# Three weight buffers per expert stream in layer 0 only, two in layer 1, with layer 1's residual left in SBUF

### Which function is being tuned?

```python
def reference(...):
    for l in range(DEPTH):                      # DEPTH = 2
        need_ctx = l < DEPTH - 1
        ...                                     # four mixing branches, merged; xs = xs + ...
        hl2 = modulate(rmsnorm(xs, norm2_g[l]), mod_l[3], mod_l[4])
        if need_ctx:
            ...
            f = hier_moe(jnp.concatenate([hc2.reshape(-1, d), hl2.reshape(-1, d)], axis=0), *moe_args)
            ...
        else:
            f_lat = hier_moe(hl2.reshape(-1, d), *moe_args)
        xs = xs + mod_l[5] * f_lat.reshape(b, n, d)
    return rmsnorm(xs, final_norm_g)

def hier_moe(h, w_group, b_group, w_router, b_router, w_gate, w_up, w_down):
    ...                                         # top-1 of 4 groups, then top-2 of its 8 experts
    def expert_block(args):
        xblk, e = args
        return (jax.nn.silu(xblk @ w_gate[e]) * (xblk @ w_up[e])) @ w_down[e]
    ...                                         # results weighted by the gates and added per token
```

### Which lines change?

`AHEAD`, the number of streams and of buffer sets, was 3 in both layers and is now `(3, 2)` by layer; the tables, loops and semaphore counts take `m = AHEAD[L]`. In layer 1 two experts are loaded ahead instead of three, and expert 2 is the first of the loop's loads. As no weights lie over `XT` in layer 1, the store of the residual, its load and the wait for that load are gone there. The gathers still run three blocks ahead, over two row buffers: that of block 2 waits until block 0's rows are turned.

```diff
-AHEAD = 3
-MAXBLK = 26 * AHEAD
+AHEAD = (3, 2)
+MAXBLK = 78
...
         def sync_experts_ahead(sp, L):
+            m = AHEAD[L]
             if L == 0:
                 sp.wait_ge(sig("ada_used"), KT * GROUPS)
-            for x in range(AHEAD):
+            for x in range(m):
                 if x == 1:
                     sp.wait_ge(sig("out_projected"), 8 * L + 8)
                 if x == 2:
...
         def sync_moe(sp, L):
+            m = AHEAD[L]
             sp.wait_ge(sig("experts_listed"), L + 1)
-            n = sp.value_load(listed[0:1, 5 * E:5 * E + 1], min_val=1, max_val=E - AHEAD)
+            n = sp.value_load(listed[0:1, 5 * E:5 * E + 1], min_val=1, max_val=E - m)
             with sp.Fori(0, n) as i:
...
-                    sp.wait_ge(lk(f"{name}_loaded", L), 16 * i + 16 * AHEAD)
+                    sp.wait_ge(lk(f"{name}_loaded", L), 16 * i + 16 * m)
...
         def tensor_moe(pe, L):
+            m = AHEAD[L]
...
             with pe.Fori(0, n) as i:
-                for h in range(AHEAD):
-                    b = AHEAD * i + h
+                for h in range(m):
+                    b = m * i + h
...
         def pool_moe(pool, L):
+            m = AHEAD[L]
...
-            for b in range(AHEAD):
-                gather(gidx[:, b:b + 1], b)
+            for b in range(3):
+                if b == m:
+                    pool.wait_ge(lk("rows_turned", L), 1)
+                gather(gidx[:, b:b + 1], b % m)
...
-                    pool.wait_ge(lk("rows_turned", L), b + 1)
+                    pool.wait_ge(lk("rows_turned", L), b + 4 - m)
                     pool.sem_inc(sig("steps"), 1)
-                    gather(gi[:, h:h + 1], h)
+                    gather(gi[:, h:h + 1], (h + 3) % m)
...
             weigh(g0 // 2)
-            dve.wait_ge(sig("residual_moved"), 32 * L + 32)
+            if AHEAD[L] == 3:
+                dve.wait_ge(sig("residual_moved"), 32 * L + 32)
...
                 sync_experts_ahead(sp, L)
                 sync_moe(sp, L)
+                if AHEAD[L] < 3:
+                    continue
                 sp.wait_ge(sig("tensor_ended_stage"), met(L, "experts"))
                 sp.dma_start(XT[:, :, lo(L):], kept[L]).then_inc(sig("residual_moved"), 16)
```

More of the change, by code:

```diff
@@ L173, in backbone @@
         sidx = sb("sidx", [P, NBT], I32)
-        gi = sb("gi", [P, AHEAD], I32)
-        si = sb("si", [P, AHEAD], I32)
+        gi = sb("gi", [P, max(AHEAD)], I32)
+        si = sb("si", [P, max(AHEAD)], I32)
         pend = sb("pend", [P, 4, 32])
@@ L1632, in first_hot, with turn_of @@
                 dve.drain()
-            def third_of(out, val):
-                dve.tensor_scalar(out, val, 1.0 / 3, -1.0 / 3, ALU.mult, ALU.add)
+            def turn_of(out, val):
+                dve.tensor_scalar(out, val, 1.0 / m, -(m - 1) / (2.0 * m), ALU.mult, ALU.add)
                 dve.drain()
@@ L1642, in third_of @@
                 dve.drain()
-                dve.scalar_tensor_tensor(out, out, -3.0, val, ALU.mult, ALU.add)
+                dve.scalar_tensor_tensor(out, out, -float(m), val, ALU.mult, ALU.add)
                 dve.drain()
@@ L1712, in vector_router @@
             uses, turn, late = (wk(1500 + 32 * i, 32) for i in range(3))
-            mine = [wk(1600 + 32 * i, 32) for i in range(AHEAD)]
-            ends = [wk(1700 + 32 * i, 32) for i in range(AHEAD)]
-            dve.tensor_scalar(uses, iota32, float(AHEAD), None, ALU.is_lt)
+            mine = [wk(1600 + 32 * i, 32) for i in range(m)]
+            ends = [wk(1700 + 32 * i, 32) for i in range(m)]
+            dve.tensor_scalar(uses, iota32, float(m), None, ALU.is_lt)
             dve.drain()
@@ L1724, in vector_router @@
             dve.drain()
-            third_of(turn, late)
-            for i in range(AHEAD):
+            turn_of(turn, late)
+            for i in range(m):
                 dve.scalar_tensor_tensor(mine[i], turn, float(i), nb, ALU.is_equal, ALU.mult)
             dve.drain()
-            for i in range(AHEAD):
+            for i in range(m):
                 dve.tensor_tensor_scan(ends[i], mine[i], mine[i], 0.0, ALU.add, ALU.bypass)
@@ L1735, in vector_router @@
             dve.tensor_tensor(rounds, ends[0][:, 31:32], ends[1][:, 31:32], ALU.max)
-            for i in range(AHEAD):
+            for i in range(m):
                 dve.scalar_tensor_tensor(mine[i], turn, float(i), ends[i], ALU.is_equal, ALU.mult)
             dve.drain()
-            dve.tensor_tensor(rounds, rounds, ends[2][:, 31:32], ALU.max)
+            if m == 3:
+                dve.tensor_tensor(rounds, rounds, ends[2][:, 31:32], ALU.max)
+                dve.tensor_tensor(mine[2], mine[2], nb, ALU.subtract)
+            else:
+                dve.tensor_tensor(mine[1], mine[1], nb, ALU.subtract)
+                dve.drain()
             dve.tensor_tensor(mine[0], mine[0], mine[1], ALU.add)
-            dve.tensor_tensor(mine[2], mine[2], nb, ALU.subtract)
             dve.drain()
-            dve.tensor_tensor(mine[0], mine[0], mine[2], ALU.add)
-            dve.drain()
-            dve.scalar_tensor_tensor(first, mine[0], float(AHEAD), turn, ALU.mult, ALU.add)
+            if m == 3:
+                dve.tensor_tensor(mine[0], mine[0], mine[2], ALU.add)
+                dve.drain()
+            dve.scalar_tensor_tensor(first, mine[0], float(m), turn, ALU.mult, ALU.add)
             dve.tensor_scalar(ends[0], uses, -1024.0, 1024.0, ALU.mult, ALU.add)
@@ L1748, in vector_router @@
             dve.tensor_tensor(late, ends[0], first, ALU.add)
-            dve.tensor_scalar(blk, blk, float(AHEAD), None, ALU.mult)
+            dve.tensor_scalar(blk, blk, float(m), None, ALU.mult)
             dve.drain()
@@ L1817, in vector_router @@
             dve.tensor_copy(tab[0:1, :], tf[0:1, :])
-            third_of(far_, nth(1))
+            turn_of(far_, nth(1))
             dve.tensor_scalar(last_, far_, 1.5, None, ALU.is_gt)
-            dve.tensor_scalar(lf[0:1, 5 * E:5 * E + 1], lf[0:1, 5 * E:5 * E + 1], -float(AHEAD), 1.0, ALU.add, ALU.max)
+            dve.tensor_scalar(lf[0:1, 5 * E:5 * E + 1], lf[0:1, 5 * E:5 * E + 1], -float(m), 1.0, ALU.add, ALU.max)
             for j in range(3):
@@ L1825, in vector_router @@
             dve.drain()
-            for j in range(3):
+            for j in range(3 if m == 3 else 0):
                 a0, a1, a2 = (PLACE[buf][j] for buf in range(3))
@@ L1851, in pairs @@
             e.wait_ge(sig("experts_listed"), L + 1)
-            return e.value_load(tab[0:1, NBT:NBT + 1], min_val=1, max_val=MAXBLK // AHEAD)
+            return e.value_load(tab[0:1, NBT:NBT + 1], min_val=1, max_val=MAXBLK // AHEAD[L])
         def lk(name, L):
@@ L1885, in sync_moe @@
         def sync_moe(sp, L):
+            m = AHEAD[L]
             sp.wait_ge(sig("experts_listed"), L + 1)
-            n = sp.value_load(listed[0:1, 5 * E:5 * E + 1], min_val=1, max_val=E - AHEAD)
+            n = sp.value_load(listed[0:1, 5 * E:5 * E + 1], min_val=1, max_val=E - m)
             with sp.Fori(0, n) as i:
-                at = lambda c, lo_, hi: sp.value_load(listed[0:1, bass.ds(i + (E * c + AHEAD), 1)], min_val=lo_,
+                at = lambda c, lo_, hi: sp.value_load(listed[0:1, bass.ds(i + (E * c + m), 1)], min_val=lo_,
                                                       max_val=hi)
@@ L1906, in sync_moe @@
             for name in names:
-                sp.wait_ge(lk(f"{name}_loaded", L), 16 * n + 16 * AHEAD)
+                sp.wait_ge(lk(f"{name}_loaded", L), 16 * n + 16 * m)
                 sp.sem_inc(sig("steps"), 1)
         def tensor_moe(pe, L):
+            m = AHEAD[L]
             n = pairs(pe, L)
@@ L1920, in tensor_moe @@
             with pe.Fori(0, n) as i:
-                for h in range(AHEAD):
-                    b = AHEAD * i + h
-                    loads = pe.value_load(tab[0:1, bass.ds(AHEAD * i + h, 1)], min_val=16, max_val=16 * E)
+                for h in range(m):
+                    b = m * i + h
+                    loads = pe.value_load(tab[0:1, bass.ds(m * i + h, 1)], min_val=16, max_val=16 * E)
                     pe.wait_ge(lk("turned_out", L), b + 1)
@@ L1937, in tensor_moe @@
                     last.then_inc(lk("hidden_turned", L), 1)
-                    turn_rows(16 * i + 16 * (1 + (h + 1) // AHEAD), (h + 1) % AHEAD)
+                    turn_rows(16 * i + 16 * (1 + (h + 1) // m), (h + 1) % m)
                     pe.wait_ge(lk("hidden_out", L), b + 1)
@@ L1959, in scalar_moe @@
             with act.Fori(0, n) as i:
-                for h in range(AHEAD):
-                    b = AHEAD * i + h
-                    act.wait_ge(lk("gate_up", L), 2 * b + (2 * AHEAD + 1))
+                for h in range(m):
+                    b = m * i + h
+                    act.wait_ge(lk("gate_up", L), 2 * b + (2 * m + 1))
                     act.activation(act_t, ps[2][:, 0:256], ACT.Silu).then_inc(lk("silu", L), 1)
@@ L1965, in scalar_moe @@
```

(39 more changed lines are left out.)

### What did one profiled run look like?

How to read it: one execution, slowest core, us unless ns; L and a number is a source line. 1 busy time by engine, 2 the same in 40 slices (tenths; PEclk the granted TensorE clock), 3 DMA queues, 4 the chain that set the end, 5 groups by cost and what they waited for, 6 DMA issues and landing times.

```text
span 2904.0 us, 33718 instructions
## 1 busy us (share of the span) xinstructions
PE 2567.9 (88%) x12387; PEld 1490.5 (51%) x12388; DVE 669.5 (23%) x1730; ACT 502.8 (17%) x1164; POOL 193.7 (7%) x231
## 2 busy tenths in 40 slices
PE   7989989899999997997899689889989969988785
PEld 3554455554444444444455347556668855544443
DVE  1334251552010013100001133442441130000002
ACT  3132200542000002110011032210330011100001
POOL 5000000000000000111111100000000001111110
PEclk9989999999999997999999889999999979999998
DMA  7201102112555445899999612111114489999951
GB/s 249 73 30 51 44 1 72 22 38 106 205 204 202 167 152 232 349 425 426 421 390 424 238 45 72 51 44 60 50 52 152 156 324 376 425 422 418 418 251 58
DMA packets 166761, 573.00 MB, mean 197 GB/s; under 512 B 24394, under 2 KB 131464, under 8 KB 136208
## 3 DMA queue, kind: packets, MB, share of 16 engines
q1 hardware_dynamic: 150960, 547.97, 48.7%
q0 software_dynamic: 14880, 20.68, 2.1%
q10 hardware_dynamic: 832, 3.15, 0.3%
HBM read 571.46 MB, written 25.43 MB: 206 GB/s over the span
## 4 chain that ended last, share of the span: by engine, by line
PE 64%; DMA 22%; DVE 6%; DVEq 2%; ACT 2%; issue 2%; ACTq 1%; POOL 1%; SPq 0%; POOLq 0%
DMA state<-in_moe_w_up_dram 21%; PE banks L1490 17%; PE banks L586 14%; PE banks L1930 7%; PE banks L588 4%; PE banks L1945 3%; PE banks L1537 3%; PE banks L675 2%; PE banks L1056 1%; PE banks L865 1%; PE banks L459 1%; PE banks L1397 1%; PE banks L843 1%; PE banks L1043 1%; PE banks L1408 1%
## 5 line engine op out<-in xcount | busy, mean ns | idle before, releaser
L1930 PE MATMUL banks<-state 128*64 128x256 f32 x4416 | 523.8, 391 | 59.6 <-DMA state<-in_moe_w_gate_dram 33.4
L1490 PE MATMUL banks<-state 128*128 128x512 f32 (+1 forms) x1536 | 499.5, 487 | 0.4 <-ACTq L358 0.4
L586 PE MATMUL banks<-state 128*128 128x512 f32 (+1 forms) x1216 | 448.3, 526 | 18.9 <-ACTq L358 7.8
L1930 PEld LDWEIGHTS banks<-state 128*64 128x64 f32 x4416 | 316.9, 135 | 286.5 <-issue 83.0
L1490 PEld LDWEIGHTS banks<-state 128*128 128x128 f32 x1536 | 290.5, 190 | 208.7 <-issue 188.9
L586 PEld LDWEIGHTS banks<-state 128*128 128x128 f32 x1216 | 233.3, 194 | 220.1 <-issue 193.6
L1945 PE MATMUL banks<-state,scr 128*64 128x512 f32 x1104 | 252.1, 598 | 9.4 <-ACT scr L1965 9.4
L1976 DVE TENSOR_TENSOR scr<-scr,banks 128x256 f32<-128x256 f32 x69 | 29.0, 421 | 526.0 <-PE banks L1930 526.0
L1945 PEld LDWEIGHTS banks<-state,scr 128*64 128x64 f32 x1104 | 77.6, 136 | 135.8 <-issue 114.4
L588 PE MATMUL banks<-state 128*128 128x256 f32 (+1 forms) x640 | 127.6, 359 | 0.0
L588 PEld LDWEIGHTS banks<-state 128*128 128x128 f32 x640 | 112.7, 190 | 16.1 <-issue 2.7
(11 more groups left out here) (328 smaller groups left out, 2258.1 us busy)
## 6 DMA issues: line engine op xcount, KB each, us to landing
state<-in_moe_w_gate_dram SPq DMA_DIRECT2D x60, 2048.0 KB, 15.0
state<-in_moe_w_up_dram SPq DMA_DIRECT2D x60, 2048.0 KB, 15.0
state<-in_moe_w_down_dram SPq DMA_DIRECT2D x60, 2048.0 KB, 15.2
state<-in_w_in_dram SPq DMA_DIRECT2D x76, 1024.0 KB, 5.2
state<-in_w_ada_dram SPq DMA_DIRECT2D x48, 1024.0 KB, 6.6
state<-in_w_branch_dram SPq DMA_DIRECT2D x32, 512.0 KB, 3.5
state<-in_w_out_dram SPq DMA_DIRECT2D x8, 1024.0 KB, 5.2
state<-moe_outputs POOLq DMA_DIRECT2D x6, 1024.0 KB, 8.9
```

The costliest lines, as they stand in the source:

```text
L586: last = pe.matmul(bank[:, t["t0"]:], w, hT[:, k, t["t0"]:], start=(k == 0), stop=(k == KT - 1))
L1490: last = pe.matmul(bank[:, t0:], slot(m, width, 256)[:, k, P * half:P * half + P], rhs, start=(k == 0), stop=(k == width - 1))
L1930: last = pe.matmul(ps[2 + j][BLK * q:BLK * q + BLK, 0:256], x, hidden_half(third(h, j), k, q), start=(k == 0), stop=(k == KT - 1))
```

### What were the times without the change?

| what | value |
|---|---|
| median of the timed runs | 2907.83 us (2906.53 to 2908.94) |
| profiled execution | 2905.85 us, span in the trace 2904.0 us |
| granted TensorE clock, mean | 0.957 |
| PE busy, whole span | 2567.9 us, 88% |
| layer 1 MoE, 2500 to 2600 us: PE busy, DMA share, GB/s | 86.62 us of 100, 1.01, 422 |
| layer 1 MoE, 2600 to 2700 us: the same | 79.84 us of 100, 1.01, 419 |
| layer 1 router, 2360 to 2400 us: PE busy, clock, GB/s | 17.75 us of 40, 0.59, 329 |
| layer 1: experts loaded ahead, experts loaded in the loop, blocks run | 3, 26, 33 |
| traffic 2814 to 2817 us (behind block 28's scatter) | 89 GB/s |
| traffic 2826 to 2848 us (behind the scatters of blocks 29 and 30) | 0 GB/s |
| traffic 2851 to 2855 us (behind block 31's scatter) | 1 GB/s |
| first load of `moe_outputs` for the combine | issued 2868.0 us, 6.98 us in the chain |

### What happened to the run time?

New time over old: 0.9898, so faster.

The changed kernel takes 2877.64 us (median of 4 runs, 2873.16 to 2878.21) against 2907.18 us before: a ratio of 0.9898, 95% interval 0.9881 to 0.9915, so 29.5 us less. The forecast was 2905 us with a range of 2899 to 2912, and gave a gain of over 0.2% a chance of 0.23; the gain is 1.0%. The profiled execution took 2877.77 us, its span is 2875.9 us against 2904.0.

The account below looks back on a forecast made before the run. The prediction took layer 1's MoE to be bound by the weight stream, 15.2 us per expert. Its terms, 15.2 - 12.4 - 3 - 2 - 0.4 = -2.6 us, gave about 2905 us, range 2899 to 2912.

Parts of the forecast that it names:

- a wash: Whole kernel: two larger terms nearly cancel, -2.6 us in sum, about 2905 us; within 0.2% had a chance of 0.62.
- the stream would carry one expert more, +15.2 us: Layer 1's MoE loop: expert 2, no longer loaded during the router, joins the weight stream that bounds the loop, +15.2 us.
- four blocks behind the last load would become three, -12.4 us: Layer 1's tail behind block 28: 33 blocks become 32 in two streams, leaving three behind it, -12.4 us.
- no other expert had a second block: Layer 1's tail: only block 31's scatter moves anything, so expert 28 alone has a second block; no separate size.
- two buffer sets would bring no stall: Layer 1's loop: a 12.43 us block frees each buffer within the 15.2 us of the next load; no further stall.
- the first gather would get about 3 us shorter, -3: Layer 1's start: the gather takes 5.50 us beside expert 2's load, 2.1 us on a quiet queue; about -3 us.
- a few router operations go, -0.4: Layer 1's router: a few operations fall away, -0.4 us.
- the last scatter would get 2 us shorter without the residual's reload beside it: Layer 1's end: the last scatter takes 4.10 us beside the residual's reload, about 2 without; -2 us.
- The named danger: Layer 1's loads: SyncE's in-order issue lets a late down hold the next gate, 0.5 us for each of 27 experts, about 2918 us.

### Why was the prediction wrong?

The forecast was a wash: 2905 us from 2907.83, with 15.2 us lost to one more expert's weights in the loop and 12.4 us won by one block less at the end. Measured was 2877.64 us. The mechanism was read rightly (a stream of weights that bounds the loop, then a tail of blocks), but it was fed with a wrong list of experts. Blocks are numbered from 0, and experts below by their weights; the chain of waits is the work that ended last, followed back from the end.

**The main cause.** Layer 1 runs two blocks fewer behind its last weight load, while the loop still holds 26 loads. From the landing of the last `up` matrix to the loading of the outputs the chain shows 66.62 us before and 39.72 us after; two blocks of 12.43 us are 24.9 of these 26.9. Adding two blocks without rows to the changed kernel brought it back to 2902.12 us, where the kernel before took 2907.05 in the same runs.

**Where the two blocks come from.** The program lists every expert that it loads ahead as used, with tokens or not. Expert 2 has no tokens in layer 1, so going from three loaded ahead to two took it off the list: 28 experts instead of 29. The last on the list, expert 31, has 65 tokens and so a second block, which comes a round after its first (as many blocks later as there are streams); then the round is filled up. The four combinations, all measured, with the place of the last expert's first block and a time from 15.23 us per load and 12.43 per block:

| streams, empty expert | last expert's block | loads in the loop | blocks behind it | 15.23 x loads + 12.43 x blocks | measured, us | against before in the same runs |
|---|---|---|---|---|---|---|
| three, kept (before) | 28 | 26 | 31 second, 32 is last: 4 | 445.7 | 2907.18 | |
| three, dropped | 27 | 25 | 30 second, 32 is last: 5 | 442.9 | 2903.67 | -2.5 |
| two, kept | 28 | 27 | 30 second, 31 is last: 3 | 448.5 | 2904.55 | -1.7 |
| two, dropped (after) | 27 | 26 | 29 second and last: 2 | 420.8 | 2877.64 | -29.5 |

With 5.3 us taken off the two-stream rows (3.3 at the start, 2 at the last scatter, as in the trace after) the differences from before are -2.8, -2.5 and -30.2 by the sum, and -2.5, -1.7 and -29.5 measured; with the 2.2 us that its own trace shows at the start, the two-stream kernel with the empty expert comes to -1.4. Neither half of the change is worth more than 3 us alone by the medians, nor more than about 6 by their intervals: dropping the empty expert saves a load and moves the last expert into the stream with the longest filling-up; two streams with the empty expert shorten the tail by one block and pay with a load. Together the load is paid for and the second block ends the last round exactly.

**Step by step.**

- That the stream would carry one expert more, +15.2 us: the step that failed. It took all three experts loaded ahead for ones with tokens. The third was the empty one, so nothing entered the loop in its place; the stretch from the first block to the last load is 405.60 us against 405.75. With the empty expert kept on the list of the two-stream kernel, the 15.2 us were there (15.23).
- That four blocks behind the last load would become three, -12.4 us: the same error again. With 28 experts they become two, -24.9 us. That no other expert had a second block, read from scatters that moved nothing, was right: expert 31 is the only one over 64 tokens. The scatters that had been looked at were those of the tail, and they say nothing of the first three experts. The gathers of the first three blocks moved 0.16 MB before, 36 rows and a little, and 0.22 MB after; the first figure alone does not tell an empty block from small ones, but it was a reason to count the tokens.
- That two buffer sets would bring no stall: right. From the loop's first gate load to its last, 25 loads further on, are 379.49 us after and 379.98 before. A block takes 12.43 us and frees its buffers within the 15.2 us of the next load. From 2700 to 2780 us the stream moved 420 GB/s before and 422 after. The Trainium skill, "DMA: Bandwidth & Descriptors", section "Bandwidth", has 425 GB/s for a 16 MB load from HBM, issued from GpSimd, and calls it near the fabric's rate; by that the stream had almost nothing left for more buffers to win. The traces agree, with 420 GB/s over three sets of buffers and 422 over two.
- That the first gather would get about 3 us shorter, -3, and a few router operations go, -0.4: right in kind, the total right in part by luck. The gather took 2.8 us instead of 5.50; the 2.1 us that it was priced with are those of gathers in the tail, which move next to nothing. Only 2.0 us of this reach the first block: from the gather's issue to the block's transposes 3.55 us after (2389.52 to 2393.07) and 5.55 before, because the block then waits for the last of the router's tables. No row stood behind the 0.4; from the router's products to the tables that the gather needs, the two-stream kernel with the empty expert took 0.2 us less than the three-stream ones. Another 1.05 us are products of the router, 5.35 us after for its first 32 against 6.03, and 0.69 for four more against 1.06; no other two-stream kernel repeats them (6.05 to 6.12, and 1.06). Together the stretch is 3.33 us shorter in this trace, and 2.2 to 2.3 in the others.
- That the last scatter would get 2 us shorter without the residual's reload beside it: right, 2.12 us against 4.10. With the residual's store and reload put back into the changed kernel it took 4.4 us to land, and the time from its issue to the loading of the outputs grew from 4.13 to 6.38 us.
- The named danger, half a microsecond lost per expert because two buffer sets tie loads to blocks: did not occur, 15.18 us per load against 15.20.

So the sum of the prediction with the list put right is 0 - 24.9 - 3 - 2 - 0.4 = -30.3 us, against -29.5 measured. The range was too narrow for what it rested on: a term of 15.2 us and one of 12.4 us came from one reading that no row had tested, the number of experts on the new list.

### What carries over to other kernels?

Where work is dealt in rounds to several streams, count the list before anything else: which entries are real, where the last and the longer ones fall, how many blocks run behind the last load. Entries that are forced in because they were prefetched before the routing was known can cost a load and a block each (26.9 us here with two streams) or next to nothing where the last round fills up anyway (2.5 us with three), and changing how many are prefetched changes the list. While weights bound the loop a padding block can hide: the stretch up to the last load took 405.75 us with the empty expert's block in it and 405.60 without, at 26 loads both times; behind the last load it costs its full time, 12.43 us here, whether or not it has rows. The counts are of this input's routing: with other tokens the same change can win, lose or do nothing, so such a result has to be tried on more than one routing; it is not shown for any other.

The Trainium skill, "Perfetto Trace Analysis", section "Identifying Performance Opportunities", says that a kernel can have several regimes with different most-contended engines, and to optimize within each. That is the case here: from 2700 to 2780 us of the kernel before the DMA queues are full and PE is partly idle, and from 2810 to 2830 us they carry 13 GB/s and PE is busy 19.47 us of 20, so a load and a block are priced in different stretches.

### What was not expected of the hardware?

The two stretches, in windows (window, us, busy time of PE, PEld, DVE, ACT, POOL, clock, DMA share, GB/s), of the kernel before:

```profile
2700.00:2780.00 80.00, 63.63 (x442) 34.87 (x439) 6.16 (x20) 6.82 (x15) 10.14 (x10) 1.00 1.01 420
2810.00:2830.00 20.00, 19.47 (x152) 10.63 (x150) 2.04 (x7) 1.75 (x4) 4.06 (x4) 1.00 0.04 13
```

and the first of them after:

```profile
2700.00:2780.00 80.00, 62.82 (x436) 34.14 (x432) 6.90 (x23) 6.82 (x15) 10.17 (x10) 1.00 1.01 422
```

The stream's pace did not depend on the number of buffer sets: 15.2 us per expert with three and with two. The small transfers at its two ends did depend on what ran beside them. The first gather of layer 1 took 5.50 and 6.52 us in the two kernels that loaded a third expert beside it. In the changed kernel, without that load, the first three gathers took 2.8 us in the median (DMA issues from 2380 to 2400 us):

```profile
state<-moe_rows,gidx POOLq DMA_INDIRECT x3, 2.8
```

The last scatter took 4.10 and 4.18 us in the three-stream kernels and 4.4 us in the two-stream kernel that brought the residual back beside it, and 2.12 and 2.13 us where no residual came back, though at most one of its rows moved.
